# Four key and value tiles of the memory moved between the later stages of the token mixer

## The diff under test

Of the run of tiles 10 to 15, tiles 10 and 11 stay. Tile 12 goes between the two head groups, tile 13 between the second group and the sums of squares, tiles 14 and 15 between the sums of squares and the output projection. ScalarE empties them at the matching places, and the bank order in the plan follows. Splits, matmuls, loads and stores are the same ones.

```diff
--- before.py
+++ after.py
@@ -86,8 +86,8 @@
         plan += [("hf", "A")] * 2 + ([("mem", "A")] * 4 if l == 0 else []) + [("ga", "A")] + [("gate", "A")] * 2 + [("hq", "A")] * 2
         plan += [("v", "A")] * 12 + [("gate", "A")] * 6
         plan += [("kv", "A")] * 5
-        plan += [("kdt", "A")] * 3 + [("kv", "A")] * 11
-        plan += [("oss", "A")] * 8
+        plan += [("kdt", "A")] * 3 + [("kv", "A")] * 9
+        plan += [("oss", "A")] * 8 + [("kv", "A")] * 2
         plan += [("out", "V")] * 8
         plan += [("wq", "V")] * 8 + [("kt", "V")] * 8 + [("pt", "A")] * 6 + [("ox", "V")] * 8 + [("wo", "V")] * 8
         if l == 0:
@@ -826,13 +826,14 @@
                     last.then_inc(kv_ready, 1)
                     if c in (4, 6):
                         kv_unit(6 + (c - 4), 2)
-                kv_unit(10, 6)
+                kv_unit(10, 2)
 
                 pe.wait_ge(kv_taken, 9 * (l + 1))
                 pe.wait_ge(a_ready, l + 1)
                 pe.wait_ge(qdec_ready, l + 1)
                 for g in range(2):
                     if g:
+                        kv_unit(12, 1)
                         pe.wait_ge(o_taken, 8 * l + 4)
                     for h in range(4 * g, 4 * g + 4):
                         for t, (t0, rows) in enumerate(TILES):
@@ -847,10 +848,12 @@
                             if c == NCH - 1:
                                 last.then_inc(o_ready, 1)
 
+                kv_unit(13, 1)
                 for h in range(HEADS):
                     pe.wait_ge(osq_ready, 8 * l + h + 1)
                     b = open_bank("oss")
                     close_bank(mm(ps[0:DV, b, 0:T], ones[0:DV, 0:DV], osq[0:DV, h, :], True, True))
+                kv_unit(14, 2)
 
                 for d in range(KD):
                     w = next_unit(10, P)
@@ -1300,21 +1303,25 @@
                             ins = f(a_full[r0:r0 + CH, t, :, pr, r0:r0 + CH], a_comp[r0:r0 + CH, pr, t, :, :], ACT.Copy)
                 ins.then_inc(a_ready, 1)
                 f(gate[0:DV, :, :], gate[0:DV, :, :], ACT.Silu).then_inc(gate_silu, 1)
-                kv_copy(10, 6)
+                kv_copy(10, 2)
 
                 for h in range(HEADS):
+                    if h == 4:
+                        kv_copy(12, 1)
                     act.wait_ge(o_ready, 8 * l + h + 1)
                     if h == 0:
                         act.wait_ge(a_ready, l + 1)
                         act.wait_ge(qdec_ready, l + 1)
                     f(osq[0:DV, h, :], ps[0:DV, 4 + h % 4, 0:T], ACT.Square).then_inc(osq_ready, 1)
                     f(o_t[0:DV, h, :], ps[0:DV, 4 + h % 4, 0:T], ACT.Copy).then_inc(o_taken, 1)
+                kv_copy(13, 1)
                 for h in range(HEADS):
                     b = take("oss")
                     f(osq[0:DV, h, :], ps[0:DV, b, 0:T], ACT.Ln, scale=1.0 / DV, bias=epsc[0:DV, 0:1]).then_inc(act_emptied, 1)
                 act.wait_ge(act_emptied, emptied("oss", 8 * l + 7))
                 for h in range(HEADS):
                     f(osq[0:DV, h, :], osq[0:DV, h, :], ACT.Exp, scale=-0.5).then_inc(ors_ready, 1)
+                kv_copy(14, 2)
 
                 norm(3 * l + 1, added("out", 8 * l), {6: 1, 8: 1}, c_xa + 8 * l)
                 unit_hi(4)
```

## What the kernel has to compute

```python
m = rms_norm(mem, g)                       # 256 memory tokens x 1024
mem_k, mem_v = m @ wk, m @ wv              # 1024 x 1024 each
...
o = (o_intra + o_inter)                    # eight heads, 96 wide
o = o * rsqrt(mean(o * o) + EPS) * onorm * silu(gate)
x = x + concatenate([o_gla, o_hg, o_rg]) @ w_out
h = rms_norm(x, norm_xattn)
x = x + mem_attend(h, mem_k, mem_v, xa_wq, xa_wo)
```

## Where the time went without the edit

| | before |
|---|---|
| measured | 1873.12 us median of 3 (1873.08 to 1874.67) |
| profiled execution | 1880.72 us, span 1878.6 us |
| TensorE matmul busy | 1783.1 us, 95% |
| VectorE, ScalarE busy | 1136.1 us, 945.4 us |
| mean granted clock of TensorE | 0.96 |
| TensorE's share of the chain that ended last | 89% |

### Its profile

The page is one execution under the profiler, slowest core; times in us unless marked ns, Lnnn a source line. Parts: engine busy times, 40 slices in busy tenths (PEclk is TensorE's granted clock), DMA queues, the critical chain, the costliest instruction groups (busy, mean ns, idle before and its releaser), DMA issues.

```text
span 1878.6 us, 32676 instructions
## 1 busy us (share of the span) xinstructions
PE 1783.1 (95%) x13577; PEld 1579.2 (84%) x13577; DVE 1136.1 (60%) x1294; ACT 945.4 (50%) x1073; POOL 81.2 (4%) x136
## 2 busy tenths in 40 slices
PE   7999999999999999999879999999999999999995
PEld 6778878899998788878779889898989989898893
DVE  5166215355543255315348878787887878787884
ACT  2344424353433144333336757676666767665672
POOL 3000110020001000020000000000000000000000
PEclk9999889899999999979879999999999999999998
DMA  8124343155457223435178979898997989899860
GB/s 198 51 91 136 126 123 119 50 173 166 151 154 180 72 86 126 134 102 164 50 264 278 362 262 366 273 365 289 330 366 260 361 274 367 288 332 344 279 214 26
DMA packets 350355, 392.22 MB, mean 209 GB/s; under 512 B 24652, under 2 KB 324840, under 8 KB 350264
## 3 DMA queue, kind: packets, MB, share of 16 engines
q1 hardware_dynamic: 345328, 381.05, 62.1%
q0 software_dynamic: 4640, 9.76, 1.5%
q10 hardware_dynamic: 296, 0.07, 0.0%
HBM read 384.78 MB, written 6.08 MB: 208 GB/s over the span
## 4 chain that ended last, share of the span: by engine, by line
PE 89%; ACT 4%; DVE 4%; issue 1%; DMA 1%; POOL 0%; DVEq 0%; ACTq 0%; SPq 0%
PE ps L607 87%; ACT ring L1106 1%; DVE w_lo L1892 1%; PE ps L1030 1%; ACT w_hi L1106 1%; ACT L1106 1%; ACT kvw_hi L1106 1%; DVE dw_lo L1457 1%; DVE ring L1748 1%; ACT low L1106 0%; DMA ring<-in_ffd_w_dram 0%; PE ps L1080 0%; DMA ring<-in_x_sample_dram 0%; PE ps L905 0%; DVE att L1755 0%
## 5 line engine op out<-in xcount | busy, mean ns | idle before, releaser
L1892 DVE TENSOR_TENSOR w_lo<-ring,w_hi 128x2048 fp32r<-128x2048 f32 x264 | 603.5, 2291 | 86.7 <-ACT w_hi L1106 79.3
L1106 ACT ACTIVATE w_hi<-ring 128x2048 fp32r<-128x2048 f32 x264 | 504.9, 1913 | 139.1 <-PE ps L607 138.4
L607 PE MATMUL ps<-w_hi,hg_hi 128*96 128x256 f32 x1408 | 398.3, 283 | 2.1 <-DVE hg_lo L1869 2.1
L607 PE MATMUL ps<-w_hi,hg_lo 128*96 128x256 f32 x1408 | 394.4, 280 | 0.0
L607 PE MATMUL ps<-w_lo,hg_hi 128*96 128x256 f32 x1408 | 393.8, 280 | 0.0
L607 PEld LDWEIGHTS ps<-w_hi,hg_hi 128*96 128x96 f32 x1408 | 228.1, 162 | 8.7 <-issue 2.3
L607 PEld LDWEIGHTS ps<-w_lo,hg_hi 128*96 128x96 f32 x1408 | 227.4, 162 | 5.7
L607 PEld LDWEIGHTS ps<-w_hi,hg_lo 128*96 128x96 f32 x1408 | 228.6, 162 | 0.0
L1457 DVE TENSOR_TENSOR dw_lo<-ring,dw_hi 128x2048 fp32r<-128x2048 f32 (+1 forms) x54 | 113.1, 2094 | 113.8 <-ACT dw_hi L1106 113.8
L1106 ACT ACTIVATE low<-ps 96x256 f32<-96x256 f32 (+6 forms) x170 | 66.2, 396 | 190.1 <-PE ps L607 179.4
L1106 ACT ACTIVATE dw_hi<-ring 128x2048 fp32r<-128x2048 f32 (+1 forms) x54 | 94.6, 1752 | 101.5 <-PE ps L607 62.1
(11 more groups left out here) (277 smaller groups left out, 2790.6 us busy)
## 6 DMA issues: line engine op xcount, KB each, us to landing
ring<-in_moe_w_dram SPq DMA_DIRECT2D x264, 1024.0 KB, 5.8
ring<-in_ffd_w_dram SPq DMA_DIRECT2D x22, 1024.0 KB, 5.3
ring<-in_ffd_w_dram SPq DMA_DIRECT2D x16, 704.0 KB, 4.6
ring<-in_w_in_dram SPq DMA_DIRECT2D x14, 768.0 KB, 4.5
ring<-in_w_in_dram SPq DMA_DIRECT2D x8, 1024.0 KB, 5.4
ring<-in_xa_wk_dram SPq DMA_DIRECT2D x8, 1024.0 KB, 5.2
ring<-in_xa_wv_dram SPq DMA_DIRECT2D x8, 1024.0 KB, 5.2
ring<-in_xa_wq_dram SPq DMA_DIRECT2D x8, 1024.0 KB, 5.1
```

What stands on the lines that cost most here:

```text
L607: return nc.tensor.matmul(out, lhsT, rhs, start=first, stop=last)
L1106: return nc.scalar.activation(out, in_, func, **kw)
L1892: V.tensor_tensor(view(w_lo, off, SLOT), view(ring, moe_slot(u) * SLOT, SLOT), view(w_hi, off, SLOT).bitcast(F32), ALU.subtract).then_inc( ...
```

## Measured

The changed kernel takes 1869.2 us, the median of ten executions (1861.52 to 1876.76), beside 1876.12 us for ten of the kernel before. That is faster, as forecast, but far from 1841 us and outside the range that ended at 1864 us.

A forecast was written before the change was run, and what follows sets the result against it. TensorE was taken to bound the kernel; filled waits (6.9 us) plus a held clock (5.4, 4.2, 3 us) gave 19.5 us a layer, 39 in all, less about 7: 1841 us, range 1831 to 1864.

The forecast's parts named there:

- about 7 us in all: Taken off the total because the clock will not hold throughout and stores and cache loads share DMA engines with projection weights.
- the 39 us that the prediction had worked out: Whole kernel: 19.5 us a layer from filled TensorE waits and a held clock, before about 7 us was taken off.
- the waits of 1.53, 2.42 and 2.99 us: Layer 0 TensorE waits for a split weight, ScalarE emptying four heads, and the gate product chain; removing them saves 6.9 us.
- The forecast of 16.5 us a layer: Before the output projection: 6.9 us of waits, 5.4 us in the second head group, about 4.2 us in square sums.
- 3 us a layer for a projection at full clock: Output projection: roughly its first 6 us ran at half clock; dense tiles holding the clock would save 3 us.
- the way in which the kernel could become slower: Head groups' small matmuls, not idle, lower the clock; about 5 us lost a layer, 1883 us; slower by over 0.2%: 0.08.

## Afterwards

### Why the prediction was right in direction and wrong in size

The kernel became 0.47% faster, 8.8 us by the ratio; the forecast was 32 us faster, 1841 us.

**The main cause is a collision of transfers that the tile move set off.** The stores of keys and values (1 MB each) wait for the last memory tile, and the cache loads (1 MB each) stand behind them in GpSimd's queue. With the last tile now just before the output projection, all four start with it, and of the projection's weights, loaded by another queue, the fourth block lands 15.0 us after issue and not 3.8. TensorE waits for it, 5.75 us in layer 0 and 5.74 in layer 1, and the granted clock falls to half (1.2 GHz) in that wait, so that the projection, 38.8 us without it, takes 47.7 and 47.5 us. With the cache loads put ahead of the stores the wait was gone and the kernel took 1850.75 us; with the stores moved behind the projection as well it took 1848.94 us, a ratio of 0.9829 to the kernel before, or 32 us. The same move of the stores in the kernel before gave 0.9982, 3.4 us. So about 23 us (0.9953 less 0.9829, of 1876 us), or 20 without those 3.4, were lost to the collision, with some 7 us of doubt either way from the two intervals; the two projections of the profiled execution show 17.6 us of it (47.7 + 47.5 less 2 x 38.8).

**The step that failed.** The prediction saw that the stores and cache loads would share the DMA engines with the projection's weights, but allowed for it, with the clock's imperfections together, about 7 us in all. That took the loads for somewhat slowed. But with the transfers out of the way the gain was 32 us, the 39 us that the prediction had worked out less about 7: as far as the two intervals allow, the clock alone used up the allowance, and nothing of it was left for the weights. They were held first, and had about a tenth of the bytes after that. Between 231 and 235 us the trace of the changed kernel has these packets of the two queues (packets, MB, share of the 16 engines):

```profile
q0 software_dynamic: 356, 1.39, 101.5%
q1 hardware_dynamic: 2, 0.00, 0.1%
```

q0 is GpSimd's queue, q1 that of the weights. The weight that was waited for landed at 245.05 us, after the last cache load (issued at 227.66, 14.1 us: 241.8). A sum was at hand in the trace of the kernel before, in the landings of the second store and of the second cache load:

```profile
out_dram<-vp POOLq DMA_DIRECT2D x1, 1024.0 KB, 7.7
ring<-in_cache_mem_v_dram POOLq DMA_DIRECT2D x1, 1024.0 KB, 7.3
```

Each was issued 0.7 us after the first of its pair, so the two stores took about 8.5 us and the two cache loads about 8.0, some 16.5 us for one pair behind the other. With the first store at 225.5 us that ends at 242.0, while the fourth block, which is needed two blocks of 4.85 us (9.7 us) after its load is issued, was needed at 239.3. A load of 3.8 us that comes only behind the transfers would land at 245.8, an estimate close to the 245.05 measured.

The Trainium skill, "DMA: Bandwidth & Descriptors" (section "Queues, rings and completion order"), says that each DMA engine takes turns between the queues that have work, a packet at a time; a packet there is a group of descriptors, and need not be what the profile counts as a packet. By the profile's count the weights' packets are about 0.5 KB and those of the stores and cache loads about 3.9 KB here (0.51 MB in 1012 packets, from 228 to 231 us of the kernel with the stores moved; 1.39 MB in 356, above), so with turns the weights move few of the bytes until the large transfers are through. The trace does not agree at first, with 356 packets to 2, and agrees later, from 236 to 239 us, when the two queues moved packet for packet:

```profile
q0 software_dynamic: 263, 1.01, 88.5%
q1 hardware_dynamic: 259, 0.13, 15.4%
```

Layer 1 has the same two phases: 383 packets to none from 797 to 801 us, then 186 to 186 from 805 to 807 us. Whether the weights' packets were first withheld at the engines, or their descriptors came late (the issue of the next block's load took 4.55 us and not 0.54), no run here tells apart.

**What was right.** The idle places were filled: the waits of 1.53, 2.42 and 2.99 us that the prediction had counted in layer 0, and their like in layer 1, vanished, and one of 0.43 us a layer came. The forecast of 16.5 us a layer up to the projection's start came out as 16.4 us in layer 0 and 13.7 us in layer 1 of the profiled execution. That execution was one of the faster ones, and its layer 0, where the clock held through both head groups, is the better case: from the first head group to the projection of layer 0 it took 29.4 us, and the profiled executions of both kernels with transfers moved 34.0.

**What was half right.** The forecast added 3 us a layer for a projection at full clock; the wait for the weights turned that into a loss. And dense tiles do not always hold the clock in the head groups: the engine was busy all through and the granted clock still fell to half after groups of 32-column matmuls, in layer 1 here, by 768 and 778 us, and in both groups of the kernel with the stores moved. That the small matmuls are the reason was not tested by itself; they are what ran just before each fall. The forecast had named this as the way in which the kernel could become slower; it cost a few us a layer, not the gain.

**The range** ended at 1864 us. No case that the prediction worked out had a new wait of TensorE in the projection.

### What to carry to other kernels

Moving work later moves everything that waits for its end: before the move, follow each semaphore of the last moved piece to the transfers that it releases, and ask what else uses the DMA engines then. A load that has 9.7 us of slack beside transfers of 4 MB in another queue is to be reckoned as landing behind all of them, as it did here in both layers, even where the queues take turns. Here a change of order in GpSimd's program, the cache loads first, was worth more than the tile move had been: 8.8 us became 30.

### What was not expected of the hardware

- The loads of one queue first stood practically still beside GpSimd's transfers, 2 packets to 356 in 4 us, and then moved packet for packet with them, 259 to 263 in 3 us but 0.13 MB to 1.01: the fourth block landed in 15.0 us in place of 3.8.
- The clock fell without idle time. TensorE was busy for all 3.00 us of each of the stretches 201 to 204 us (clock 0.60) and 210 to 213 us (0.54) in the kernel with the stores moved; the head groups' matmuls of 32 columns ran just ahead of the first and on into the second. Between the two, from 204 to 207 us, it was at 1.00, after a memory tile's dense matmuls.
- The same kernel's clock differs between executions: the ten of the changed kernel spread from 1861.5 to 1876.8 us, with mean clocks from 0.963 to 0.971.
